# Splitting units of five and six weight tiles evenly, and reordering transfers in a down phase

## What was changed

The two chunks of a unit are now as even as can be: 4+4 stays for eight tiles, 4+2 becomes 3+3 for six, 4+1 becomes 3+2 for five. In the second FFN's down phase the loads of the third output tile's weights now go out ahead of the store of the last gated tile and of the fetches of gated tiles 8 to 11; and for the later groups chunk 1 of the pair goes out ahead of the first three fetches.

```diff
         def chunks(kt):
-            return [(k, min(KC, kt - k)) for k in range(0, kt, KC)]
+            n = (kt + 1) // 2
+            return [(0, n), (n, kt - n)]
...
-                for pair, k, n in self.pair_chunks(g):
+                for chunk, (pair, k, n) in enumerate(self.pair_chunks(g)):
...
-                            last = self.down_tile(pe, g, s, k + t, self.down_place(g, k // KC, s), t)
+                            last = self.down_tile(pe, g, s, k + t, self.down_place(g, chunk, s), t)
...
                 fetched = (list(range(8, 14)), list(range(14, 22)), [])[g]
-                if g == 0:
-                    for m in fetched[:4]:
-                        self.fetch_sp(sp, m)
-                    self.hidden_sp(sp, NP - 1)
-                    fetched = fetched[4:]
-                else:
+                if g:
                     self.load_chunk(sp, g, 0)
+                    self.load_chunk(sp, g, 1)
                     for m in fetched[:3]:
                         self.fetch_sp(sp, m)
-                    self.load_chunk(sp, g, 1)
                     fetched = fetched[3:]
                 for c in range(2, DT):
                     self.load_down(sp, g, c)
+                    if (g, c) == (0, 2):
+                        self.hidden_sp(sp, NP - 1)
                     for m in fetched[:2]:
                         self.fetch_sp(sp, m)
                     fetched = fetched[2:]
```

## The program it belongs to

```python
def conv_ffn(xn, w_up, conv_w, conv_b, w_down):
    h = causal_dwconv(xn @ w_up, conv_w, conv_b)
    gate, val = jnp.split(h, 2, axis=-1)
    return (jax.nn.silu(gate) * val) @ w_down
...
        x = x + conv_ffn(rms_norm(x, f_norm_g[i]), f_w_up[i], f_conv_w[i], f_conv_b[i], f_w_down[i])
```

## Baseline

| | us |
|---|---|
| median of three executions | 2592.66 |
| the profiled execution | 2592.74 |
| its span | 2591.0 |
| TensorE (PE) matmul busy | 2510.3 (97%) |
| VectorE (DVE) busy | 1381.7 (53%) |
| GpSimd (POOL) busy | 1095.0 (42%) |
| ScalarE (ACT) busy | 1017.2 (39%) |

### One profiled run, no edit

One profiled execution on the slowest core, in us unless ns is written; L12 is line 12 of the kernel. 1 busy time (PEld: TensorE's weight loads), 2 busy tenths in 40 slices (PEclk: granted clock), 3 DMA queues, 4 the chain that ended last, 5 costly groups with the idle time before them and its releaser, 6 DMA issues.

```text
span 2591.0 us, 34139 instructions
## 1 busy us (share of the span) xinstructions
PE 2510.3 (97%) x13125; PEld 2096.8 (81%) x13125; DVE 1381.7 (53%) x1792; ACT 1017.2 (39%) x1607; POOL 1095.0 (42%) x966
## 2 busy tenths in 40 slices
PE   8999899999999999999999999989999999999997
PEld 6788788888788887788788888977878888888886
DVE  6442478777435465564564445653366556573223
ACT  5442345544332313343343334423255445452222
POOL 5323445453222225575562221102267777762221
PEclk9999999999999999999999999999999999999998
DMA  3111000000113111242241124641212222252312
GB/s 106 45 42 57 20 1 1 1 1 1 46 45 74 43 52 60 86 162 78 82 170 49 47 84 157 209 129 45 65 45 82 90 74 88 84 171 71 111 51 86
DMA packets 246610, 188.59 MB, mean 73 GB/s; under 512 B 24741, under 2 KB 228039, under 8 KB 244423
## 3 DMA queue, kind: packets, MB, share of 16 engines
q1 hardware_dynamic: 232263, 164.95, 20.7%
q10 hardware_dynamic: 14208, 21.76, 2.3%
HBM read 141.58 MB, written 40.89 MB: 70 GB/s over the span
## 4 chain that ended last, share of the span: by engine, by line
PE 64%; issue 5%; DVE 2%; POOL 2%; ACT 1%; SPq 0%; DMA 0%; POOLq 0%; DVEq 0%; ACTq 0%
PE acc_o L1715 30%; PE acc_o L2516 8%; PE bank_b L2592 5%; PE bank_a L2592 4%; PE bank_a L2516 4%; PE bank_b L2516 3%; PE acc_o L1972 2%; PE acc_o L2966 1%; POOL dense_lo L197 1%; PE bank_a L3690 1%; PE bank_b L3713 1%; PE bank_b L3322 1%; PE bank_b L3327 1%; PE bank_a L3313 1%; PE bank_b L3702 0%
## 5 line engine op out<-in xcount | busy, mean ns | idle before, releaser
L197 POOL TENSOR_TENSOR dense_lo<-dense_raw,dense_hi 128x512 fp32r<-128x512 f32 x230 | 294.7, 1282 | 807.3 <-ACT dense_hi L190 805.9
L190 ACT CAST dense_hi<-dense_raw 128x512 fp32r<-128x512 f32 x230 | 134.4, 585 | 545.1 <-PE acc_o L1715 382.1
L1715 PE MATMUL acc_o<-a_hi,dense_hi 128*128 128x512 f32 x1008 | 313.5, 392 | 5.7 <-POOL dense_lo L197 3.4
L1715 PE MATMUL acc_o<-a_lo,dense_hi 128*128 128x512 f32 x1008 | 311.5, 390 | 0.0
L1715 PE MATMUL acc_o<-a_hi,dense_lo 128*128 128x512 f32 x1008 | 310.9, 390 | 0.0
L1715 PEld LDWEIGHTS acc_o<-a_hi,dense_hi 128*128 128x128 f32 x1008 | 187.1, 188 | 46.6 <-issue 3.6
L1715 PEld LDWEIGHTS acc_o<-a_hi,dense_lo 128*128 128x128 f32 x1008 | 189.7, 188 | 40.0
L1715 PEld LDWEIGHTS acc_o<-a_lo,dense_hi 128*128 128x128 f32 x1008 | 189.6, 188 | 39.8
L403 PE MATMUL main_ps<-rounded 128*128 128x256 f32 x896 | 128.8, 295 | 8.9 <-DVE rounded L298 8.9
L403 PEld LDWEIGHTS main_ps<-rounded 128*128 128x128 f32 x896 | 114.0, 191 | 27.9 <-DVE rounded L298 23.3
L2194 DVE TENSOR_TENSOR acc_o<-acc_o,spread 128x1024 f32<-128x1024 f32 x44 | 54.2, 1232 | 154.0 <-PE acc_o L1715 148.0
(11 more groups left out here) (563 smaller groups left out, 5860.6 us busy)
## 6 DMA issues: line engine op xcount, KB each, us to landing
dense_raw<-in_f_w_up SPq DMA_DIRECT2D x88, 256.0 KB, 3.0
w_raw<-in_f_w_up SPq DMA_DIRECT2D x88, 256.0 KB, 3.0
dense_raw<-in_f_w_down SPq DMA_DIRECT2D x72, 256.0 KB, 2.8
hidden<-val SPq DMA_DIRECT2D x22, 512.0 KB, 2.6
h_f<-hidden SPq DMA_DIRECT2D x22, 512.0 KB, 5.3
w_raw_e<-in_e_w_in SPq DMA_DIRECT2D x42, 256.0 KB, 2.9
s_states<-t_hx ACTq DMA_DIRECT2D x16, 512.0 KB, 2.9
g_in<-s_inputs SPq DMA_DIRECT2D x8, 1024.0 KB, 5.0
```

Of the source, the lines that this page charges most:

```text
L190: nc.scalar.copy(self.hi[:, par, 0:n, :], self.raw[:, par, 0:n, :]).then_inc(w_hi_done, 1)
L197: pool.tensor_tensor(self.lo[:, par, 0:n, :], self.raw[:, par, 0:n, :], self.hi[:, par, 0:n, :].bitcast(F32), op=ALU.subtract).then_inc(w_ ...
L1715: last = nc.tensor.matmul(acc[:, h * HALF:(h + 1) * HALF], w[:, chunk, j, :], x[:, k + j, h * HALF:(h + 1) * HALF], start=first, stop=final)
```

## Measured

Run time went up by 0.66%.

The changed kernel takes 2608.35 us (median of six, 2606.42 to 2612.70) against 2591.46 us before (median of six): the ratio is 1.0066, 95% interval 1.0053 to 1.0079. It is 17 us slower.

A forecast was written before the change was run, and what follows sets the result against it. TensorE was taken to bound the kernel; +1.2 us per five-tile group and +0.7 us per six-tile group of the first FFN made +3.8 us, trimmed for slack to +3 us: 2595.5 us, range 2591 to 2599 us.

The forecast's parts named there:

- to lose 1.2 us by the end of its third unit: Each five-tile group: 0.9 us wait goes, 1.3 us comes, third unit ends about 0.8 us later still: +1.2 us.
- later slack may take back some: Whole kernel: slack after the delays may recover part of the summed +3.8 us, leaving +3 us.
- a term put at nothing: Units behind the third in each five-tile group: the prediction's sum holds no loss for them.
- 0.7 us in each six-tile group: First FFN, pair's chunk 1: TensorE comes at 900.1, weights at 900.5 to 900.8, +0.7 us a group.
- The reordered transfers were given nothing: Second FFN's down phase: the reordered transfers lie on nobody's path, so no gain was forecast.
- The 0.9 us that TensorE waited ahead of a group's third unit: Five-tile groups: this 0.90 us wait, from one tile hiding too little of the next chunk's rounding, goes.
- its wait for that unit's chunk 1: Five-tile groups, third unit: the 1.50 us wait while GpSimd builds tables is not removed.
- The five-tile pair's new wait: Pair's chunk 1 in five-tile groups: TensorE arrives earlier and waits 1.3 us for weights behind the last gated tile.
- The strongest way to the other side: Five-tile groups: new pair wait stays away, old 0.90 and 1.50 us waits vanish: minus 4.8 us, 2588 us; faster 0.09.

## Afterwards

### Why the prediction was wrong

**The main cause.** Most of the 17 us, some 11.5, comes from the two groups of five tiles: a two-tile chunk 1 makes a ring between GpSimd and TensorE longer than TensorE's own work. GpSimd writes the next mixer's table into its one buffer once TensorE has read the last one, then prepares chunk 1 of the weight unit (its lo part, the rounding remainder); TensorE multiplies chunk 1 and reads the table. Before, a turn of this ring was shorter than the 9.74 us that TensorE needs for a unit: chunk 1's weights were ready 0.85 us before TensorE came. After, one more tile (1.37 us, 6.86 us over five) has moved from beside the ring into it, and the lo part is 0.26 us longer (0.82 against 0.56 us). The turn takes 10.71 us and sets the pace. The added 1.6 us less the room of 0.85 us make 0.8 us; the other 0.2 us that a unit lost go with a slower write of the table (3.78 against 3.66 us) and TensorE's slower start after a wait (0.73 against 0.61 us for the first two matmuls). The ten units behind the third of each group lose about 0.97 us each, 9.8 us together. With five tiles put back to 4+1 alone, the kernel took 2596.82 us and the units 9.74 us. With the split kept and chunk 1's lo part moved ahead of the table's writes, four of the first group's five units took 9.74 us as well (10.05 to 10.09 us in the second group, where ScalarE's copies of the table came onto the chain), so it is the place of chunk 1 in the ring that costs, not the size of the chunks.

**The step that failed.** The prediction took a five-tile group to lose 1.2 us by the end of its third unit, then nothing: "later slack may take back some". By the third unit it was nearly right: from the last residual add ahead of the group to that of the third unit, the changed kernel took 1.0 and 0.8 us longer than the kernel with only the transfers reordered. What it left out are the five units behind, in each of the two groups: a term put at nothing that measured 9.8 us. It summed the waits that stood in the profile and didn't ask how much room the units without a wait had. They had 0.85 us before TensorE would wait for chunk 1, and the change needs 1.6 us. An idle-time table shows the waits that exist, not those that are close.

**The six-tile groups.** The first two units of a down phase run as a pair, chunk 0 of both and then chunk 1 of both. Predicted was 0.7 us in each six-tile group for weights that come late to the pair's chunk 1. With the six-tile split kept and the five-tile one put back, the first FFN took 857.9 us against 854.7 us with only the transfers reordered: 3.2 us, of which the two six-tile groups have 1.2 and 1.8 us. The sign was right and the wait mis-sized and partly misplaced: TensorE waits first for the second accumulator, which VectorE still reads for the last gated tile (1.2 us in three of the four groups, a six-tile one among them, and 0.3 us in the other).

**Right.** The reordered transfers were given nothing, and alone they took 1.0002 of the time before. The 0.9 us that TensorE waited ahead of a group's third unit went, and its wait for that unit's chunk 1, which stands behind the table's writes, was not removed (1.50 us before, 1.93 us after). The five-tile pair's new wait came at 1.2 us where 1.3 us was forecast, but for the second accumulator and not for weights, so that its size is in part luck. The strongest way to the other side, both old waits gone, did not come about.

**What stays open.** The sum from the traces: 9.8 us in the later units, 1.7 us in the rest of the five-tile groups and 3.1 us in the six-tile groups, 14.6 us against the trace with only the transfers reordered. That is the whole difference of the two traced spans (2604.7 and 2590.2 us); but the traced execution of the changed kernel is its fastest, and the medians lie 17 us apart. The other 2 us were not traced to a place; profiles of kernels with the same code ahead of the first FFN reach it up to 5.3 us apart (678.3 to 683.6 us), so single traces don't settle it.

### What to carry to other kernels

Where two engines hand buffers to each other in every turn of a loop, as GpSimd and TensorE did here, add up the whole ring (write, handover, use, release) and set it beside the work of the bound engine: the difference is the room, and no list of waits shows it while it is positive. Even chunks help where a chunk hides the next one's preparation, as the 0.9 us wait that went shows. Where other work sits between the chunks' preparations, as the table does here, the last chunk lies in the ring and should be small: 4+1 took 9.74 us a unit and 3+2 10.71 us. If one engine's program order puts a long build ahead of a short step on the path, moving the short step cuts that ring, but look for what waits for the build next.

The Trainium skill, Perfetto Trace Analysis, section "Optimization Strategy", says that a gap which repeats on the engine that should be full can mean that on-chip memory lacks room for the next tile, and names buffer count and tile sizes. Here a gap of 0.67 us in every later unit came with one table buffer and the size of chunk 1, by way of GpSimd's order; a second table buffer was not tried.

### What the runs showed of the hardware

TensorE's clock fell inside the kernel after short waits. At the start of the second group's up phase, which the change does not touch, TensorE waited 2.39 us in the trace before and 2.80 us after. The stretch from 980 to 985 us, before, after, and with the transfers alone (wait of 2.7 us there); the third figure from the right is the granted clock:

```profile
980.00:985.00 5.00, 3.63 (x16) 3.02 (x17) 3.44 (x4) 1.64 (x2) 4.87 (x7) 1.00 0.34 97
```

```profile
980.00:985.00 5.00, 3.89 (x10) 3.08 (x11) 3.48 (x3) 1.34 (x2) 4.92 (x7) 0.67 0.35 104
```

```profile
980.00:985.00 5.00, 5.00 (x18) 3.96 (x18) 3.95 (x3) 0.78 (x1) 4.92 (x7) 0.74 0.37 105
```

After the waits of 2.80 and 2.7 us the granted clock of the stretch was 0.67 and 0.74, and pairs of matmuls stood 0.85 us apart instead of 0.45. From the last residual add of the group ahead to the first of this one it took 119.2 us before and 120.9 to 121.0 us in the three other traces with the same split of the pair there; 0.3 to 0.4 us of the difference is the longer wait, and the other 1.4 us go with the clock. The transfers alone show it too, so it isn't the change's doing: the trace before is the only one of the six without it. It came also after the 2.91 us wait with the pair's split put back (0.66 from 1090 to 1095 us), and after a wait of 1.42 us, with a second short one behind it, with both lo parts ahead of the build (0.77 from 1095 to 1100 us); the wait of 1.93 us in the changed kernel left it at 1.00 (1090 to 1100 us). So in these traces the length of a wait alone does not tell whether the clock falls. The Trainium skill, TensorE: Matmul & The Clock Gate, section "Part 1: The HAM clock gate", says that the clock has two levels, 1.2 and 2.4 GHz; the traces agree, with 0.85 against 0.45 us from pair to pair.

In the changed kernel GpSimd's subtraction of 128x384 took 1.64 us where it began beside VectorE's subtraction of the last gated tile of a six-tile group (two operands from on-chip memory), and 1.01 us in most other places. The Trainium skill, SBUF — State Buffer, section "Who interferes with whom", says that a VectorE instruction with two such inputs contends with a GpSimd instruction that reads the same memory; these rows agree.
